# Silu straight to gates and queries, one tanh for each decay gate, the keys on VectorE, and another order of the work

**Trace summary.** How to read it: one execution, slowest core, us unless ns; L and a number is a source line. 1 busy time by engine, 2 the same in 40 slices (tenths; PEclk the granted TensorE clock), 3 DMA queues, 4 the chain that set the end, 5 groups by cost and what they waited for, 6 DMA issues and landing times.

```text
span 688.1 us, 14290 instructions; the slowest of 8 cores (680.2 to 688.1 us)
## 1 busy us (share of the span) xinstructions
PE 607.9 (88%) x4528; PEld 360.1 (52%) x4528; DVE 472.2 (69%) x815; ACT 485.8 (71%) x856; POOL 231.7 (34%) x278
## 2 busy tenths in 40 slices
PE   0139999989898999999999699999999999998895
PEld 0126556555555575545444555655646556455442
DVE  0314687989999998877589942756657565566776
ACT  2609999988898988869265633667567675767585
POOL 6000013634445654526511002142332413413374
PEclk9999999999999999998799799999999999999998
DMA  8999404380726311347978474221417215225444
GB/s 261 177 162 229 85 1 80 49 159 8 115 64 124 78 39 23 63 95 117 296 211 291 152 138 77 71 47 54 85 49 161 48 55 100 63 93 171 176 174 183
DMA packets 41796, 79.56 MB, mean 116 GB/s; under 512 B 3534, under 2 KB 28778, under 8 KB 38908
## 3 DMA queue, kind: packets, MB, share of 16 engines
q0 software_dynamic: 7408, 40.16, 32.2%
q1 hardware_dynamic: 34316, 38.50, 17.1%
HBM read 90.47 MB, written 22.04 MB: 164 GB/s over the span
## 4 chain that ended last, share of the span: by engine, by line
PE 63%; DMA 9%; DVE 9%; issue 8%; ACT 7%; POOL 3%; DVEq 0%; ACTq 0%; SPq 0%; POOLq 0%
PE P L625 17%; DMA mem<-ada_w 6%; PE P L802 6%; PE P L756 4%; DMA st_h<-mem 3%; PE Y L756 2%; PE S L625 2%; PE X L756 2%; DVE mem L1537 2%; PE O L625 2%; PE O L896 2%; PE S L874 1%; PE Y L862 1%; PE S L756 1%; PE O L756 1%
## 5 line engine op out<-in xcount | busy, mean ns | idle before, releaser
L625 PE MATMUL P<-hT,mem 128*128 128x512 bf16 x776 | 179.9, 379 | 3.4 <-ACT mem L1207 2.0
L625 PEld LDWEIGHTS P<-hT,mem 128*128 128x128 bf16 x776 | 73.9, 98 | 85.7 <-issue 7.1
L1910 POOL TENSOR_TENSOR mem<-mem 128x512 bf16<-128x512 f32 x24 | 27.8, 1156 | 139.0 <-ACT mem L1246 132.6
L1482 DVE TENSOR_TENSOR_SCAN mem<-consts_sb,mem 128x516 f32<-128x516 f32 x36 | 48.8, 1354 | 4.1 <-DVE mem L1480 0.5
L1644 DVE TENSOR_TENSOR mem<-P,mem 128x512 bf16<-128x512 f32 x32 | 21.9, 683 | 38.8 <-PE P L625 38.8
L802 PE MATMUL P<-mem,hT 128*128 128x256 bf16 x384 | 45.3, 273 | 0.2 <-DVE mem L1647 0.2
L1866 POOL TENSOR_TENSOR mem<-mem,ge 128x512 bf16<-128x512 f32 x24 | 27.1, 1132 | 52.2 <-DVE mem L1537 52.2
L625 PE MATMUL O<-hT,mem 128*128 128x512 bf16 x184 | 42.8, 379 | 0.8 <-ACT mem L1081 0.7
L1666 DVE TENSOR_TENSOR mem<-S,mem 128x512 bf16<-128x512 f32 x48 | 32.7, 684 | 11.2 <-PE S L874 11.0
L802 PEld LDWEIGHTS P<-mem,hT 128*128 128x128 bf16 x384 | 37.5, 98 | 5.3 <-issue 0.7
L1880 POOL TENSOR_TENSOR ogT<-ogT,mem 128x512 bf16<-128x512 bf16 x24 | 29.4, 1225 | 26.3 <-ACT mem L1157 26.2
(11 more groups left out here) (388 smaller groups left out, 1539.2 us busy)
## 6 DMA issues: line engine op xcount, KB each, us to landing
mem<-ada_w POOLq DMA_DIRECT2D x12, 1024.0 KB, 13.5
y<-mem SPq DMA_DIRECT2D x14, 512.0 KB, 4.7
mem<-x POOLq DMA_DIRECT2D x3, 2048.0 KB, 18.7
mem<-w_h POOLq DMA_DIRECT2D x6, 1024.0 KB, 15.0
mem<-x SPq DMA_DIRECT2D x12, 512.0 KB, 6.6
mem<-w_h POOLq DMA_DIRECT2D x8, 768.0 KB, 8.0
mem<-w_v POOLq DMA_DIRECT2D x8, 512.0 KB, 9.4
mem<-w_o POOLq DMA_DIRECT2D x4, 1024.0 KB, 13.4
```

Source lines behind the costliest of these rows:

```text
L625: mm = eng.matmul(bank[:, :], lhsT=W[:, kc, c0:c0 + 128], rhs=hT[:, kc, tok0:tok0 + 512], start=kc == 0, stop=kc == 7)
L1482: eng.tensor_tensor_scan(out=lx[d][q], data0=starts, data1=lx[d][q], initial=0.0, op0=ALU.mult, op1=ALU.add if (d == 0) == (p < 4) else AL ...
L1910: eng.tensor_tensor(out=rs1, in0=r1[n % 2], in1=gates(h)[:, p * 512:(p + 1) * 512], op=ALU.mult).then_inc(*g_w.up((h, p)))
```

**Old kernel.**

| | us |
|---|---|
| median of 3 runs | 693.95 (693.94 to 698.35) |
| the profiled execution, its own time | 689.85 |
| its span on the slowest core | 688.1 |
| TensorE busy | 607.9 (88%) |
| ScalarE busy | 485.8 (71%) |
| VectorE busy | 472.2 (69%) |
| GpSimd busy | 231.7 (34%) |

**Reference program.**

```python
def even_mixer(h, s0_a, s0_b, lb, w_in, gk_w, gk_b, gn_w, w_out):
    p = h @ w_in
    aq, ai, af_f, af_b, ag, bq, bk, bv, bg, bl_f, bl_b = jnp.split(p, EVEN_SPLIT_IDX, axis=-1)
    def log_forget(a):      # lbf: a learned lower bound for each column
        return jnp.logaddexp(jnp.log(lbf), jnp.log1p(-lbf) + jax.nn.log_sigmoid(a))
    lf_f = hd(log_forget(af_f), H_A)
    lf_b = hd(log_forget(af_b), H_A)
    o_a, st_a = bidir_scan(hd(jax.nn.silu(aq), H_A), (-jnp.expm1(lf_f), -jnp.expm1(lf_b)),
                           hd(ai, H_A), (lf_f, lf_b), s0_a)
    ...                     # GLA: o_b, st_b from bq, bk, bv and log_sigmoid(low @ gk_w + gk_b) / 16
    o = jnp.concatenate([o_a, o_b], axis=2)
    o = group_rms_norm(o, gn_w) * jax.nn.silu(jnp.concatenate([ag, bg], axis=-1))
    return o @ w_out, st_a, st_b
```

**Modification.**

- For gates (g, all stages) and queries (q, stages 0 to 3) ScalarE now writes `Silu` of the bank to the buffer in which VectorE left the product before. The 36 products on VectorE, the two fp32 buffers `tq`, `gnh` and the bias of the exponential are gone.
- For the decay gates (a, b of stages 0 to 3) ScalarE writes the tanh to `kr`; the `Ln` reads `kr` and writes `lr`. The key (1 - f, an affine function of the tanh) is made in place in `kr` by a VectorE `tensor_scalar`, the new event C, after the `Ln`. Before, ScalarE wrote the tanh to `lr`, made the key from it by an `Identity` activation into `kr`, and took the `Ln` in place.
- The wait for GpSimd's event E of the stage before (it moves the chunk ends out of `lr`) goes from the tanh to the `Ln`.
- The four engines' lists in `ORDER` are other ones, made by a planner that counts VectorE and GpSimd as excluding each other. The events are the same but for C. Layer 1's code is not changed.

```diff
@@ ORDER (the first lines of two of the four lists) @@
     "ACT": """
-        h20 h22 h26 h24 h06 h00 h04 h02 b02 a02 q02 L020 L021 s6 s4 s5 X021 s7 e1 X020 v05 b00 g020 v04 a00 g000 q00 a12 g100 v00 g120 L000 h16 T021 h14 L120
-        X000 l42 h12 h10 v01 L001 q12 v15 b12 X001 A02 b01 a01 L010 L011 L121 T020 g010 v03 q01 X010 T000 b10 v10 a10 X120 X011 g110 O020 T010 v14 T001 A00
-        A12 b11 v02 T011 X121 q10 L101 R020 L111 L100 q11 a22 T120 b22 a11 X111 T121 g220 L221 O010 X101 L110 l40 L220 q22 b21 X110 A10 X100 O000 v11 T111 b20
...
+        h02 h04 h00 h06 h20 a00 h26 h22 h24 b00 L001 L000 s6 s7 v00 s4 v04 v01 s5 e1 v05 X000 g000 b02 q00 g100 a02 h16 h12 h10 L021 L020 X001 v11 l42 h14 a10
+        v14 b01 X021 L011 a01 T000 L010 L100 v13 q01 X011 q10 b10 g110 q02 A00 T011 v02 b11 v03 g020 X010 L101 X020 L111 g010 v15 T001 g120 a11 T010 b12 L121
+        T020 L110 T021 X100 A02 v10 O000 X101 q11 a20 v12 a12 L200 O010 L120 X111 l40 T100 R000 X110 X121 q12 l41 b20 b21 O020 L211 T101 T111 L201 A10 R010
...
     "DVE": """
-        h03 h27 h25 h21 h23 h05 h07 h01 X021 X020 q02 c6 M021 c5 M020 c7 c4 g020 g000 q00 g100 g120 h11 h13 X000 h15 h17 X001 q12 S0210 S0200 X120 K021 M000
-        M001 X010 X011 X121 q01 M010 K020 g010 S0000 S0010 M011 g110 O020 M120 K000 K011 S0100 q10 K001 M121 K010 S0110 q11 m10 X111 X101 S1200 X100 M111
...
+        h23 h01 h21 h07 h03 h27 h05 h25 C000 X000 c5 c7 c6 X001 c4 h13 h15 C001 M000 h17 C021 h11 X021 C011 X011 M001 X010 X020 C020 m10 C100 M011 M021 C010
+        S0000 S0010 X100 K000 K011 M010 S0110 X111 M020 S0210 X101 C101 m11 K001 K010 X121 M100 S0200 O000 K021 C110 S0100 C111 M101 X110 X120 m12 O010 M111
...
@@ -1068,20 +1064,23 @@
                 elif u[0] == "l":
                     act.wait_ge(*g_z.at("low"))
                     eng.copy(out=low[96:128, 512 * u[2]:512 * u[2] + 512], in_=bank[96:128, :]).then_inc(*a_u0.up(u))
-                elif u[0] == "g" or (u[0] == "q" and n < 4):
-                    i = halved.index(u)
-                    if i >= 2:
-                        act.wait_ge(*d_u0.at(halved[i - 2]))
-                    eng.activation(out=tq[i % 2], in_=bank[:, :], func=AF.Tanh, scale=0.5).then_inc(*a_u0.up(u))
+                elif u[0] == "g":
+                    half = n % 2 if n < 4 else u[3]
+                    if n == 1:
+                        act.wait_ge(*p_h.at(last_turn("PE", 0, QORD[1])))
+                    elif n >= 2:
+                        act.wait_ge(*d_o0.at(("O", 4, u[2], half) if n == 5 else ("O", 2 + half if n == 4 else n - 2, u[2], 0)))
+                    eng.activation(out=sg[half][:, 512 * u[2]:512 * u[2] + 512], in_=bank[:, :], func=AF.Silu).then_inc(*a_u0.up(u))
+                elif u[0] == "q" and n < 4:
+                    if n:
+                        for d in range(2):
+                            act.wait_ge(*d_m0.at(("M", n - 1, u[2], d)))
+                    eng.activation(out=qr[u[2]], in_=bank[:, :], func=AF.Silu).then_inc(*a_u0.up(u))
                 elif u[0] in "ab":
                     d, q = "ab".index(u[0]), u[2]
                     if n:
-                        act.wait_ge(*g_x.at(("E", n - 1, q, d)))
                         act.wait_ge(*d_m0.at(("M", n - 1, q, d)))
-                    eng.activation(out=lr[d][q], in_=bank[:, :].rearrange("p (c t) -> p c t", t=128), func=AF.Tanh, scale=0.5).then_inc(*a_u0.up(u))
-                    act.wait_ge(*a_u0.at(u))
-                    act.wait_ge(*d_set.at("lbn"))
-                    eng.activation(out=kr[d][q].rearrange("p (c t) -> p c t", t=128), in_=lr[d][q], func=AF.Identity, scale=lbt[:, 16 + n:17 + n], bias=lbt[:, 4 + n:5 + n]).then_inc(*a_kk.up(u))
+                    eng.activation(out=kr[d][q], in_=bank[:, :], func=AF.Tanh, scale=0.5).then_inc(*a_u0.up(u))
                 elif u[0] in "yz":
                     d, q, c = "yz".index(u[0]), u[2], 12 + 2 * "yz".index(u[0]) + n - 4
                     act.wait_ge(*g_x.at(("E", n - 1, q, d)))
@@ -1099,8 +1098,11 @@
             def logs0(e):
                 _, p, q, d = e
                 if p < 4:
-                    act.wait_ge(*a_kk.at(gate0(p, q, d)))
-                    eng.activation(out=lr[d][q], in_=lr[d][q], func=AF.Ln, scale=lbt[:, 4 + p:5 + p], bias=lbt[:, 8 + p:9 + p]).then_inc(*a_l0.up(e))
+                    act.wait_ge(*a_u0.at(gate0(p, q, d)))
+                    act.wait_ge(*d_set.at("lb2"))
+                    if p:
+                        act.wait_ge(*g_x.at(("E", p - 1, q, d)))
+                    eng.activation(out=lr[d][q], in_=kr[d][q].rearrange("p (c t) -> p c t", t=128), func=AF.Ln, scale=lbt[:, 4 + p:5 + p], bias=lbt[:, 8 + p:9 + p]).then_inc(*a_l0.up(e))
                 else:
                     act.wait_ge(*a_u0.at(gate0(p, q, d)))
                     eng.activation(out=lr[d][q], in_=lr[d][q], func=AF.Ln, bias=one_ap).then_inc(*a_l0.up(e))
@@ -1115,8 +1117,7 @@
                 else:
                     act.wait_ge(*p_h.at(last_turn("PE", 0, QORD[0])))
                 sc = 1.0 if p < 4 else 1.0 / 16
-                kw = dict(bias=nln2_ap) if p < 4 else {}
-                eng.activation(out=Ep[i % 2].rearrange("p (c t) -> p c t", t=128), in_=x, func=AF.Exp, scale=sc, **kw)
+                eng.activation(out=Ep[i % 2].rearrange("p (c t) -> p c t", t=128), in_=x, func=AF.Exp, scale=sc)
                 eng.activation(out=Em[i % 2].rearrange("p (c t) -> p c t", t=128), in_=x, func=AF.Exp, scale=-sc).then_inc(*a_x0.up(e))
 
             def gains0(e):
@@ -1345,15 +1346,13 @@
             def setup():
                 eng.memset(cst_t[:, 0:1], EPS)
                 eng.memset(cst_t[:, 1:2], 1.0)
-                eng.memset(cst_t[:, 2:3], LNK)
-                eng.memset(cst_t[:, 3:4], -LN2).then_inc(*d_set.up("cst"))
+                eng.memset(cst_t[:, 2:3], LNK).then_inc(*d_set.up("cst"))
                 eng.memset(onesb[:, :], 1.0 / 128).then_inc(*d_set.up("ones"))
                 dve.wait_ge(*ld_c.end())
                 eng.tensor_scalar(out=identb[:, :], in0=consts[:, C_ID:C_ID + 128], scalar1=1.0, scalar2=None, op0=ALU.mult).then_inc(*d_set.up("id"))
                 dve.wait_ge(*a_set.at("A"))
                 eng.tensor_tensor(out=lbt[:, 0:4], in0=colsA[:, 80:84], in1=colsA[:, 84:88], op=ALU.subtract).then_inc(*d_set.up("lbd"))
                 eng.tensor_scalar(out=lbt[:, 12:16], in0=colsA[:, 88:92], scalar1=-1.0, scalar2=None, op0=ALU.mult).then_inc(*d_set.up("lb3"))
-                eng.tensor_scalar(out=gnh[:, :], in0=colsA[:, 64:72], scalar1=0.5, scalar2=None, op0=ALU.mult).then_inc(*d_set.up("gnh"))
                 dve.wait_ge(*a_set.at("lb"))
                 eng.tensor_scalar(out=lbt[:, 4:8], in0=lbt[:, 0:4], scalar1=-0.5, scalar2=0.5, op0=ALU.mult, op1=ALU.add).then_inc(*d_set.up("lb1"))
                 eng.tensor_scalar(out=lbt[:, 8:12], in0=lbt[:, 0:4], scalar1=0.5, scalar2=0.5, op0=ALU.mult, op1=ALU.add).then_inc(*d_set.up("lb2"))
@@ -1457,20 +1456,6 @@
                         eng.tensor_tensor(out=grow[:, (cg - 4) * 512:(cg - 3) * 512], in0=bank[0:NSEG, :], in1=grow[:, (cg - 4) * 512:(cg - 3) * 512],
                                           op=ALU.add).then_inc(*d_u0.up(u))
                     return
-                dve.wait_ge(*a_u0.at(u))
-                if u[0] == "q":
-                    dst = qr[u[2]]
-                    if u[1]:
-                        for d in range(2):
-                            dve.wait_ge(*d_m0.at(("M", u[1] - 1, u[2], d)))
-                else:
-                    half = u[1] % 2 if u[1] < 4 else u[3]
-                    if u[1] == 1:
-                        dve.wait_ge(*p_h.at(last_turn("PE", 0, QORD[1])))
-                    elif u[1] >= 2:
-                        dve.wait_ge(*d_o0.at(("O", 4, u[2], half) if u[1] == 5 else ("O", 2 + half if u[1] == 4 else u[1] - 2, u[2], 0)))
-                    dst = sg[half][:, 512 * u[2]:512 * u[2] + 512]
-                eng.scalar_tensor_tensor(out=dst, in0=tq[halved.index(u) % 2], scalar=1.0, in1=bank[:, :], op0=ALU.add, op1=ALU.mult).then_inc(*d_u0.up(u))
 
             def scans0(e):
                 _, p, q, d = e
@@ -1482,13 +1467,21 @@
                 eng.tensor_tensor_scan(out=lx[d][q], data0=starts, data1=lx[d][q], initial=0.0, op0=ALU.mult,
                                        op1=ALU.add if (d == 0) == (p < 4) else ALU.subtract).then_inc(*d_x0.up(e))
 
+            def keys0(e):
+
+                _, p, q, d = e
+                dve.wait_ge(*a_l0.at(("L", p, q, d)))
+                dve.wait_ge(*d_set.at("lbn"))
+                eng.tensor_scalar(out=kr[d][q], in0=kr[d][q], scalar1=lbt[:, 16 + p:17 + p], scalar2=lbt[:, 4 + p:5 + p], op0=ALU.mult,
+                                  op1=ALU.add).then_inc(*d_k0.up(e))
+
             def decayed0(e):
                 _, p, q, d = e
                 i, ix = Ma.index(e), Xa.index(("X", p, q, d))
                 dve.wait_ge(*a_x0.at(("X", p, q, d)))
                 if p < 4:
```

(71 more changed lines are left out.)

**Forecast.** The prediction took TensorE to bound layer 0's stage (busy 266.3 of 280 us). VectorE's relief, 3 to 6 us of waits, and added table loads about cancel: net about -2 us, so 692 us, range 683 to 704.

**After the run.** Slower: a run takes 1.9% more time than it did.

The changed kernel takes 708.45 us (707.64 to 708.89, 4 runs) against 694.67 us before: a ratio of 1.0186, with a 95% interval of 1.0148 to 1.0225. It is slower by 13.8 us. The forecast was 692 us in a range of 683 to 704.

A forecast was written before the change was run, and what follows sets the result against it.

The forecast's parts named there:

- little is left of either sum: Layer 0, 60 to 340 us: VectorE nets about 14 us less, ScalarE gains 5 to 13 us; little of either reaches the path.
- net about -2 us: Whole kernel: 3 to 6 us of TensorE's waits given back, about as much taken by more loads before bank-freeing activations.
- The strongest way to the slower side: Between 60 and 120 us, ScalarE already busy 58.6 of 60: about ten loads reach TensorE, ending near 706 us.
- The table loads: ScalarE, layer 0: if each turn between Silu and Exp or Ln costs a load, 20 to 27 more, 26 to 35 us.
- the relief of VectorE: Layer 0: lighter VectorE and shorter chains from projection to gate give back 3 to 6 us of TensorE's waits.
- The price of the key: VectorE, layer 0: 24 affine keys, 128x512 fp32 from and to SBUF, at 0.4 to 0.45 us, 10 us in all.
- products less keys: VectorE, layer 0: 36 products go, 24.3 us, and 24 keys come, 10 us; about 14 us less net.

**Why the prediction was wrong.**

**What it was.** The changed kernel is slower by 13.8 us, and the main cause is one stall at the start of stage 1. The changed lists finish stage 0's last 512 tokens late. SyncE's queue goes in a fixed sequence and holds four other transfers behind the stores of those tokens: the stores of the first 1024 tokens and the initial states of stage 1. They go out at 143.8 us and later, the last store lands at 161.4 us, VectorE stands still for 9.7 us, and TensorE for 9.9 us. TensorE then runs at a granted clock of 0.50 before it is back at 1.00. With nothing changed but those four transfers issued ahead of the late ones, the wait is gone from every core and the kernel takes 695.96 us, 1.0002 (0.9971 to 1.0033) of the kernel before, where the change had 1.0186 (1.0148 to 1.0225). So in the slowest core's time, which is the metric, the stall is worth the change's whole 1.9%. In the mean of the eight cores' spans it is worth 12.2 us (703.1 us in the changed kernel, 690.9 with the four transfers ahead, on two chips), and some 4 us over the kernel before (687.0) remain. "Level" is also a sum of two parts: the same arithmetic in the lists of the kernel before had no long wait on a store and still took 1.0136 (1.0070 to 1.0203) of the time before, through added table loads. The new lists with their transfers in time bring that back to 1.0002.

**"On the path little is left of either sum; net about -2 us."** This is the step that failed. The forecast summed operations that go and come, and took the four new lists as neutral: it had no term for a wait on a transfer, and that wait measured 9.9 us of TensorE. It read ScalarE's and VectorE's work against TensorE's and never asked what SyncE's fixed sequence does when the lists finish the token blocks in another order. The material was there: the kernel's code shows the sequence, and in VectorE's new list the last block's first state update (K021) stands behind those of the other blocks (K000, K011, K001, K010), where it stood ahead of K000 before. The path that set the loss went from GpSimd over a transfer to VectorE to TensorE, and no engine's busy time shows it.

**"The strongest way to the slower side: about ten table loads reach TensorE; near 706 us."** The time was close by chance; the mechanism of the loss was another one. In the changed kernel ScalarE was as busy between 60 and 120 us as before (58.6 us each), TensorE too (58.6 against 58.9 us), and its long wait, at 156 to 166 us, was for VectorE.

**The table loads.** The prediction said 20 to 27 more, and 245 to 253 us of ScalarE between 60 and 340 us. Measured: 18 more (46 against 28), and 246.1 us. That a turn between Silu and `Exp` costs a load is now shown: four loads stand before `Exp`, where the kernel before has none after its tanh. The Trainium skill, in "ScalarE: Activation LUTs", section "Table sets: the hidden batching unit", says that tables come in named sets, that `exp` and `tanh` share one, and that calls should be batched by set. The trace agrees: Exp follows tanh without a load. What these loads are worth was underrated, at least in the old lists, those of the kernel before. With these lists and the new arithmetic the kernel took 704.49 us, with 50 loads; with Tanh put in Silu's place (which gives other gates and queries, for the time alone) it took 687.48 us, with 28. That is 17.0 us (measured on two chips; 1.0136, 1.0070 to 1.0203, against 0.9890, 0.9838 to 0.9941, of the kernel before) for 22 loads of 1.283 us, or 28.2 us. So 60% of their time reached the slowest core's end, and 13.0 us, under half, the mean of the cores' spans. TensorE's clock has a share in it: the mean granted clock over cores and runs was 0.963 with the 50 loads and 0.974 with the 28 (0.969 and 0.973 in the kernel before on the same chips), and TensorE was busy for 613.4 us against 607.0 with the same work. The forecast had let the relief of VectorE and the loads cancel in full.

**The price of the key and VectorE's relief.** The key was estimated at 0.4 to 0.45 us, from a row of twice the columns and 16-bit output; it took 0.559 us, so 13.3 us in place of 10, and products less keys are 11.0 us in place of 14. Even so VectorE fell by 19.5 us between 60 and 340 us (231.0 to 211.5), where the stall also shifts work past 340 us, and by 18.7 us over the whole span (472.2 to 453.5). Most of the rest is that the same instructions became shorter: the scan from 1354 to 1287 ns, the product of the queries from 817 to 771 ns, that of the keys from 868 to 804 ns. That is about 6.4 us over 36 of each. With the old lists and the new arithmetic the three took 1315, 857 and 799 ns, and with Tanh for Silu there 1357, 866 and 822 ns, together as long as in the kernel before. So most of it goes with the new lists. They were made to keep VectorE and GpSimd apart; that this is how they do it is not shown. The gain of the new arithmetic without its loads is shown: with Tanh for Silu in the old lists the kernel runs at 0.9890 (0.9838 to 0.9941) of before, against the -2 us forecast for relief and loads together.

**Why the repaired kernel is level and not faster.** The repaired kernel is the changed one with the four transfers ahead. In it stage work ends earlier than before: the last transposed key at 319.3 us against 324.0. Then TensorE waits 5.4 us for the second half of the output weights, which GpSimd's new list issues at 322.7 us; the kernel before issued it at 315.6 us and had no wait for it. The mean of the eight cores' spans, over the runs, is 690.9 us in the repaired kernel and 687.0 in the kernel before on the same chip; the slowest cores, which set the time, are level. How much the 46 loads cost in the new lists was not isolated: Tanh in Silu's place took only four of them away, and the kernel stayed within the interval (1.0137, 1.0096 to 1.0178, against 1.0186).

**What to carry to other kernels.**

When a change reorders work, follow each buffer that the new order finishes later to the queue that stores it, and look at what else stands behind it in that queue: here two stores whose data came 12 us later than that of the transfers behind them (142.3 against 130.1 us) held these up. A planner of four engines whose fifth, the transfer queue, keeps a sequence by hand must carry that sequence along. And count a function's table loads by its neighbours: an activation that saves another engine an instruction of 0.68 us can cost 1.28 us each time it stands between `Exp` and `Ln`.
